# The transposes of the chosen experts move ahead of TensorE's last two units of the last gate

### What is the reference?

```python
def _layer(x, xc, c, c_ctx, lp, rope, update_ctx):
    mod = (jax.nn.silu(c) @ lp['w_ada'] + lp['b_ada'])[:, None, :]
    sh1, sc1, gt1, sh2, sc2, gt2 = jnp.split(mod, 6, axis=-1)
    ...
    x = x + gt1 * _rms(y, lp['g_post_mix'])
    h2 = _modulate(_rms(x, lp['g_pre_ffn']), sh2, sc2)
    x = x + gt2 * _rms(_peer(h2, lp), lp['g_post_ffn'])   # gt2: "the last gate"

def _peer(h, lp):
    q = (hf @ lp['peer_w_query']).reshape(t, PEER_HEADS, 2, PEER_KEY_DIM // 2)
    sc = jnp.einsum('thpk,hpnk->thpn', q, lp['peer_subkeys'])
    ...                                                    # top 16 of 128, twice, then top 16 of 256
    idx = jnp.take_along_axis(cand_i, pos, axis=-1)        # 8 heads x 16 experts for each token
    gate = jax.nn.softmax(top_s, axis=-1)
    act = jax.nn.gelu(jnp.einsum('td,thkd->thk', hb, u[ib]))
    return jnp.einsum('thk,thkd->td', gb * act, v[ib])
```

### What was edited?

TensorE's program runs six of the eight gt2 units, then waits for the list of experts and transposes it, then runs the last two units, and then waits for the gates of the experts and transposes those.

```diff
-            for i in range(GT2_UNITS):
+            for i in range(GT2_UNITS - 2):
                 gt2_unit(i)
             for x, sel in enumerate((M.sel_i, M.sel_g)):
+                if x:
+                    gt2_unit(GT2_UNITS - 2)
+                    gt2_unit(GT2_UNITS - 1)
                 pe.wait_ge(sel_ok, x + 1)
                 for i in range(2):
                     t = pe.matmul(ps[half(i), 4 + x + 2 * i, 0:OWN], sel[half(i), :, :].rearrange("p c e -> p (c e)"),
                                   M.ident[half(i), half(i)], start=True, stop=True)
                 t.then_inc(sel_t, 1)
```

### What did one profiled run look like?

One profiled execution on the slowest core, in us unless ns is written; L12 is line 12 of the kernel. 1 busy time (PEld: TensorE's weight loads), 2 busy tenths in 40 slices (PEclk: granted clock), 3 DMA queues, 4 the chain that ended last, 5 costly groups with the idle time before them and its releaser, 6 DMA issues.

```text
span 1158.3 us, 9863 instructions; the slowest of 8 cores (1149.2 to 1158.3 us)
## 1 busy us (share of the span) xinstructions
PE 954.9 (82%) x4001; PEld 428.9 (37%) x4001; DVE 427.0 (37%) x707; ACT 107.7 (9%) x232; POOL 128.2 (11%) x135
## 2 busy tenths in 40 slices
PE   0599998999999999999997668588877777767774
PEld 0234434544344444465752123143333333332331
DVE  4710175553332112314430025645344344343342
ACT  4201202100000002211110021000000000000000
POOL 2000000000000000000000000243233232332200
PEclk9789999999999999999999978577888898899987
DMA  9999999999999998999899999799999999999996
GB/s 276 343 341 332 339 340 340 335 310 343 347 330 295 325 334 261 345 342 335 253 334 345 340 338 347 236 332 344 343 327 345 340 332 341 340 332 325 343 340 209
DMA packets 55372, 376.44 MB, mean 325 GB/s; under 512 B 6672, under 2 KB 7584, under 8 KB 12960
## 3 DMA queue, kind: packets, MB, share of 16 engines
q1 hardware_dynamic: 34416, 236.49, 60.8%
q0 software_dynamic: 18464, 134.25, 34.1%
q10 hardware_dynamic: 2448, 5.09, 1.3%
HBM read 375.27 MB, written 0.52 MB: 324 GB/s over the span
## 4 chain that ended last, share of the span: by engine, by line
DMA 49%; PE 45%; DVE 3%; POOL 1%; issue 1%; ACT 1%; SPq 0%; ACTq 0%; DVEq 0%
DMA u<-peer_u,idx 27%; PE ps L845 10%; PE ps L975 7%; PE ps L933 7%; PE ps L886 5%; DMA w<-wo 4%; DMA v<-peer_v,idx 4%; DMA w<-ka 3%; DMA x_rest<-x_restT 2%; DMA w<-gt 2%; PE ps L1102 2%; PE ps L1132 2%; DMA w<-ada 2%; DMA w<-ckv 2%; PE ps L858 2%; DMA w<-wq 2%
## 5 line engine op out<-in xcount | busy, mean ns | idle before, releaser
L803 DVE SCALAR_TENSOR_TENSOR u<-u,ps 128x1024 f32<-128x1024 f32 x128 | 151.3, 1219 | 228.4 <-DMA u<-peer_u,idx 228.2
L1244 PE MATMUL ps<-h_hi,ident_r 128*128 128x512 f32 x256 | 126.1, 493 | 92.1 <-DVE u L803 91.5
L546 DVE SCALAR_TENSOR_TENSOR acc<-w,c,acc 128x2048 f32<-128x2048 f32 x56 | 131.6, 2351 | 136.6 <-DMA w<-fill 135.4
L295 POOL DMA_INDIRECT u<-peer_u,idx x64 | 60.0, 937 | 822.3 <-DVE idx L771 734.5
L1254 PE MATMUL ps<-v,wz 128*64 128x512 f32 x512 | 139.3, 671 | 7.7 <-DMA v<-peer_v,idx 7.5
L1244 PEld LDWEIGHTS ps<-h_hi,ident_r 128*128 128x128 f32 x256 | 54.1, 211 | 177.1 <-DVE u L803 168.9
L1245 PE MATMUL ps<-h_lo,ident_r 128*128 128x512 f32 x256 | 114.5, 447 | 0.0
L933 PE MATMUL ps<-x_kv,w 128*128 128x448 f32 x256 | 102.5, 561 | 6.7 <-DMA w<-ka 6.7
L975 PE MATMUL ps<-w,x_kv 128*128 128x512 f32 x192 | 84.4, 596 | 0.0
L845 PE MATMUL ps<-w,h_own 128*64 128x512 f32 (+1 forms) x384 | 83.8, 579 | 0.0
L295 POOL DMA_INDIRECT v<-peer_v,idx x64 | 60.0, 937 | 163.9 <-PE ps L1254 158.2
(11 more groups left out here) (243 smaller groups left out, 718.2 us busy)
## 6 DMA issues: line engine op xcount, KB each, us to landing
w<-fill SPq DMA_DIRECT2D x56, 1024.0 KB, 13.5
w<-ada SPq DMA_DIRECT2D x32, 1024.0 KB, 21.1
w<-gate SPq DMA_DIRECT2D x32, 1024.0 KB, 10.2
w<-wo SPq DMA_DIRECT2D x16, 1024.0 KB, 22.1
w<-wq SPq DMA_DIRECT2D x16, 1024.0 KB, 20.3
w<-ka SPq DMA_DIRECT2D x8, 1024.0 KB, 14.6
w<-qa SPq DMA_DIRECT2D x8, 1024.0 KB, 13.1
w<-va SPq DMA_DIRECT2D x8, 1024.0 KB, 11.5
```

Source lines behind the costliest of these rows:

```text
L295: pool.indirect_dma_start(slots[t % len(slots)][:, :], None, a[src], bass.IndirectOffsetOnAxis(ap=M.idx[:, t:t + 1], axis=0)).then_inc(ld[ ...
L546: dve.scalar_tensor_tensor(M.acc[:, section, :], M.w[:, PLACE[n]:PLACE[n] + SIZE["fill"]], M.c1[:, k:k + 1], M.acc[:, section, :], ALU.mul ...
L803: dve.scalar_tensor_tensor(rows, rows, 1.0, psf[:, 512 * b:512 * b + 1024], ALU.mult, ALU.mult, accum_out=M.dots[:, t, j:j + 1]).then_inc( ...
L1244: pe.matmul(out, pick, M.h2_hi[:, j, :], start=True, stop=False)
```

### What were the times without the change?

| what | before |
|---|---|
| median of 3 runs | 1160.78 us (1160.09 to 1188.94) |
| the profiled execution | 1160.39 us, span of its slowest core 1158.3 us |
| spans of the eight cores | 1149.2 to 1158.3 us |
| busy over the span | PE 82%, DVE 37%, POOL 11%, ACT 9% |
| moved by DMA | 376.44 MB, mean 325 GB/s |
| chain that ended last | DMA 49%, of it 27% the u gathers; PE 45%; DVE 3% |
| VectorE idle before the u row products (L803) | 228.4 us, of it 228.2 us until a gather of u rows |
| gt2 weights, issue to landing | 8 transfers of 1024 KB, median 19.2 us |

### What was expected?

The prediction took the stage after the gathers start as bound by transfers (0.99 of DMA time at 340 GB/s). From 4.7 us on one core and 3 to 4 on others it took 4.3 off 1160.78: 1156.5 us, range 1153.0 to 1159.7.

### Did it help?

The kernel needs nearly the same time, 0.45% less.

| what | before | changed |
|---|---|---|
| times (executions) | 1160.09 and 1160.78 us (2) | 1155.31 us median, 1154.35 to 1156.57 (6) |
| the profiled execution | 1160.39 us | 1154.35 us |
| spans of the eight cores in it | 1149.2 to 1158.3 us, mean 1154.47 | 1144.9 to 1152.3 us, mean 1148.31 |

The ratio is 0.9955, with a 95% interval of 0.9935 to 0.9975: about 5.2 us less, well inside 2%. In some executions the cores of a die, a group of four, ran at a lower clock and took some per cent longer (four of before's six, 1184.90 to 1213.08 us), so such executions are left out of the times here, and the experiments add a mean span, taken over every die none of whose cores took over 1176 us.

A forecast was written before the change was run, and what follows sets the result against it.

The forecast's parts named there:

- That the index copy would follow the list by about half a microsecond: On TensorE after its sixth gate unit: list ready at 737.30 us, index copy at 737.85 instead of 742.55, 4.7 us sooner.
- That the last gate unit would end where it did, and hold no gather up: Last gate unit, behind the transposes: ends again near 742.1 us; the fourth group of gathers, issued about then, waits little.
- The feared other side: At the last gate weights: first gathers take bandwidth, delaying unit, gates and gathers 1 to 2 us; with core contention, about 1162 us.
- That what the start gains the end keeps: After the first gathers: the rest is bound by transfers, VectorE waiting for gathered rows, so the earlier start should be kept.
- The size of the head start on the other cores: Other cores' last gate units: they come a little closer together, so the gain may be 3 to 4 us there.
- That the first row products would wait for gathered rows anyway: First row products: they wait for gathered rows anyway, so leaving the gates' transposes behind the last unit does no harm.

### Why the kernel became faster, and where the prediction was right and wrong

**The main cause.** TensorE transposes the list of experts 4.6 us sooner after VectorE has written it (VectorE's copy of the result into idx, here the index copy, starts 0.67 us after the list instead of 5.27, mean of eight cores), so the first gather is issued 4.6 us sooner, and the hole between the last weight transfer and the first gathered bytes shrinks from 5.62 to 0.50 us of nearly idle DMA engines. Behind it the core moves 134 MB of expert rows at 0.99 of the DMA engines' time, so a sooner start is a sooner end. With the new order of TensorE's work kept and the gathers alone held back until the gates were transposed and copied, the cores' mean span, from first to last instruction, was 1166.5 us in one session (before 1166.5, changed 1160.4) and 1167.0 us in another (before 1166.7): the whole gain was gone. With VectorE's clearing of the weight tile moved forward and the gathers left as they were, nothing was gained. So it is the start of the gathers that counts, and not VectorE's own start.

**That the index copy would follow the list by about half a microsecond, once TensorE stood free by then: right.** The forecast put the index copy about 0.55 us after the end of the list; it stands at 0.64 to 0.65 us on seven of eight cores, 0.90 us on the eighth.

**That the last gate unit would end where it did, and hold no gather up: right.** It ended 4.97 us after the list, 4.88 before. The feared other side, gathers that take bandwidth from the last gate weights and bring the time to about 1162 us, did not come: on the slowest core of each kernel the last unit waited 0.58 us for its weights, where it had waited 0.62 us. The fourth token's gather, the first that must wait for the last unit, is the fifth to be issued, and issues stand 1.2 us apart, so it came 4.9 us after the first; the last unit ended 3.56 us after the first gather in the mean and 4.2 us at most. Its wait was nothing.

**That what the start gains the end keeps: right.** With one gate unit behind the transposes instead of two, the first gather was 2.5 us later and the mean span 3.4 ± 0.5 us longer: the end follows the start.

**The size of the head start on the other cores, put at 3 to 4 us: wrong, it was 3.7 to 5.7 us.** This is the step that failed. The forecast read 4.7 us on one core, took less for the others because their last two units seemed to follow more closely, and so came to 4.3 us. What sets the head start is VectorE's idle time before the index copy, which on the eight cores of the kernel before was 4.3 to 6.3 us, mean 5.27; less the 0.67 us that remains, it is 4.60 us, and on the seven other cores 4.6 us too. The stretch from the end of the sixth gate unit to the end of the eighth, 5.8 us on the core that was read, was 4.6 to 6.2 us on the others, mean 5.5: hardly closer. Both stood in the trace of every core.

The time fell by 5.2 us, to 1155.31 us, 1.2 us under the forecast point of 1156.5 us and inside its range of 1153.0 to 1159.7 us. The head start explains 0.3 us of the 0.9 us between 4.3 and 5.2 us. The rest is not told apart from the spread of executions: the interval of the ratio, with two times of the kernel before, means 2.9 to 7.5 us less, and the later session gave a ratio of 0.9963, which is 4.3 us. The cores' mean span moved somewhat more than the first gather in three comparisons: 6.16 us for 4.87 in the two profiled executions (but 4.57 us with all six of the changed kernel), 3.35 us for 2.47 between one unit and two behind the transposes, and 6.1 us for 5.7 with the gathers held back. The last two excesses (0.9 ± 0.5 and 0.4 ± 1.0 us) are not clear of their errors, so whether the end gains more than the start stays open.

**That the first row products would wait for gathered rows anyway: wrong, and without effect.** They did on six of eight cores before, but with the rows there sooner VectorE is the late one: on all eight cores the first product now starts when the clearing of the weight tile ends (748.63 us on the slowest core, with no wait before it). Moving that clearing into an idle stretch brought the first product 1.6 us forward and the mean span from 1160.4 to 1160.3 us, which is nothing: gathers are issued up to seven tokens ahead of it, and the transfers set the pace.

**Whether a neighbour fills the hole.** In the steady stage each core moves 338 to 340 GB/s. In the kernel before, core 1 moved 406 GB/s between 745 and 750 us, while core 0, whose gathered bytes began at 746 us, moved 221 GB/s; and from 743 to 744 us core 1 moved 442 GB/s and core 0 nothing. Each core's time counts from its own first instruction, so windows of two cores match only roughly. By the Trainium skill, HBM Reference, section "Specifications (TRN2)", the two cores of a pair share one memory's bandwidth, about 358 GB/s for each when both stream and about 425 GB/s for one alone. The trace, with cores 0 and 1 taken as a pair, agrees in kind: the steady rate is some 5% under the first figure, and the core whose neighbour had stopped came near the second. A hole on one core could thus be partly filled by its neighbour, and one might have expected less back than the head start; with the holes of all cores closed together, no less came back.

**Whether the early gathers overlap the end of the weights.** On the slowest core the first gather is issued at 739.69 us, while the last gate weights are still arriving (340 GB/s in the window from 738 to 740 us), and the engines are nearly empty for one window of 2 us, where they had moved nothing for three. The Trainium skill, DMA: Bandwidth & Descriptors, section "Rules for kernel authors", advises to issue a transfer early, compute, and wait for it late, so that its fixed setup cost is overlapped; the trace agrees, with the end of another stream in the place of the computation.

### What carries over to other kernels?

Where one stage's transfers end and the next stage's need an index or an address, look for the stretch in which the DMA engines move nothing, and ask which engine's program order, not which computation, puts the index late; work that waits for the last weights belongs behind the small transposes that release the next stream. Size the gain as the idle time of the consumer before its first instruction, on every core, and check that the stage behind is bound by the stream, since then it comes back in full. Put behind the transposes as many units as the wait hides: two brought the index copy to 0.7 us after the list, one left 3.1 us; three were not tried.

### What did the runs show of the hardware that was not expected?

When one core of a pair stopped streaming, its neighbour sped up within the same few microseconds: in the kernel before, core 1 moved 406 GB/s between 745 and 750 us against the 340 GB/s of the steady stretch, and core 3 moved 413 GB/s while core 2 moved 174. And the same programs ran some 11 us slower in a later session (kernel before 1171.75 us there, 1160.09 and 1160.78 us in the first; changed kernel 1166.0 and 1155.3 us). In the profiled executions of the changed kernel 6.9 us of it had come about before the list of experts was whole (742.06 against 735.17 us, mean of eight cores), and the gather stage ran at about 335 instead of 339 GB/s. So microseconds of two sessions cannot be compared, while the ratios could: 0.9955 and 0.9963.
